# A decoder layer on eight cores: squares, folded weights and samples' old rows moved, and half of the probability transposes given to a DMA

### Which function is being tuned?

```python
def layer(x, pool_hist, conv_hist, start_pos, mk, mv, ...):
    h = rmsnorm(x, g_mix)
    u = h @ w_in                                   # 1024 -> 1536
    a, val, gate = u[..., :512], u[..., 512:1024], u[..., 1024:]
    glu = val * jax.nn.sigmoid(gate)
    a_ext = jnp.concatenate([pool_hist, a], axis=1)     # 15 old rows of each sample
    g_ext = jnp.concatenate([conv_hist, glu], axis=1)   # 30 old rows of each sample
    ya = pool_mixer(a_ext, start_pos, pool_map_w, pool_map_b, pool_scale)
    yb = conv_mixer(g_ext, conv_dw_w, conv_dw_b, conv_ln_g, conv_ln_b)
    x = x + jnp.concatenate([ya, yb], axis=-1) @ w_out
    x = x + cross_attn(rmsnorm(x, g_attn), mk, mv, w_q, w_o)   # 4 heads, 256 memory tokens
    h = rmsnorm(x, g_ffn)
    x = x + (jax.nn.silu(h @ w_gate) * (h @ w_up)) @ w_down    # 2816 hidden
```

### What was edited?

`samph` and `samp` (the sums over the samples' old rows) go from the last tile's mixer to the fourth tile's, `samp` in two halves; their loads leave ahead of the last tile's load, and the four `w_qt` loads follow in the fourth tile's pool stage. Several `sq`, `tree` and `sum` steps, `silu` of the last tile and one output product move. Groups with an odd number are transposed by a DMA on SP from `Pb` straight into `PT`, so neither TensorE nor ScalarE takes part. The first tile's second half is loaded by ScalarE's queue. The samples' last products are spaced wider.

```diff
@@ -151,6 +151,8 @@
                 yield "v", t, c
             yield "ev", t, c
             yield "tanh", t, c
+            if (t, c) == (0, 3):
+                yield "sq", "n1", 2, 0
             yield "glu", t, c
             if t == 0 and c % 2 == 1:
                 yield "shift", 0, c // 2
@@ -159,12 +161,11 @@
             if (t, c) == (0, 1):
                 yield "load", "x2"
     yield "cw", 3
-    yield "sq", "n1", 2, 0
     yield "sq", "n1", 2, 1
     for t in range(2):
         for c in range(4):
             yield "a", t, c
-            if (t, c) == (0, 3):
+            if (t, c) == (0, 0):
                 yield "tree", "n1", 2
             if (t, c) == (1, 1):
                 yield "sum", "n1", 2
@@ -245,7 +246,7 @@
             yield "sq", "n1", 3, 1
         if j == 3:
             yield "tree", "n1", 3
-        if j == 5:
+        if j == 7:
             yield "sum", "n1", 3
             yield "rs", "n1", 3
     yield "cvq", 2, 0
@@ -278,6 +279,8 @@
         if c == 1:
             yield "ln", 2
     yield "silu", 2
+    yield "samph",
+    yield "samp", 0
     for c in range(4):
         yield "a", 3, c
         yield "ae", 3, c
@@ -285,14 +288,16 @@
             yield "pm", 2
         if c == 2:
             yield "pme", 2
+    yield "samp", 1
     yield "pool", 3
-    yield "sq", "n1", 4, 0
-    yield "sq", "n1", 4, 1
     for j in range(8):
         yield "wo", 2, j
-        if j == 2:
+        if j == 1:
+            yield "sq", "n1", 4, 0
+            yield "sq", "n1", 4, 1
+        if j == 3:
             yield "tree", "n1", 4
-        if j == 4:
+        if j == 5:
             yield "sum", "n1", 4
             yield "rs", "n1", 4
             yield "sq", "n2", 0, 0
@@ -307,7 +312,6 @@
 
 def last_steps():
 
-    yield "samph",
     yield "a", 4, 0
     yield "ae", 4, 0
     yield "a", 4, 1
@@ -335,24 +339,24 @@
             yield "pme", 3
     yield "sq", "n2", 1, 0
     yield "sq", "n2", 1, 1
-    yield "samp",
     yield "tree", "n2", 1
-    for j in range(4):
+    for j in range(5):
         yield "wo", 3, j
     yield from conv_steps(4)
     yield "sum", "n2", 1
-    for j in range(4, 8):
+    for j in range(5, 8):
         yield "wo", 3, j
-        if j == 5:
+        if j == 6:
             yield "lnsum", 4
             yield "ln", 4
             yield "rs", "n2", 1
         if j == 7:
             yield "h2", 0, 0
             yield "h2", 0, 1
-    yield "silu", 4
     for i in range(4):
         yield "fk", i
+        if i == 1:
+            yield "silu", 4
         yield "h2", 0, 2 + i
     yield "pm", 4
     yield "pme", 4
@@ -363,6 +367,11 @@
         yield "h2", 1, j
         if j < 2:
             yield "h2", 0, 6 + j
+        if j == 2:
+            yield "sq", "n2", 2, 0
+            yield "sq", "n2", 2, 1
+        if j == 7:
+            yield "tree", "n2", 2
 
 
 def attn_steps():
@@ -376,9 +385,10 @@
             yield "pn", u - 1
         if u == 17:
             yield "pv", 2, 6
-            yield "pv", 2, 7
         if u >= 2:
             yield "tr", u - 2
+        if u == 17:
+            yield "pv", 2, 7
         if u < 16:
             yield "ex", u
         if 6 <= u < 17:
@@ -390,15 +400,11 @@
             yield "n2ssum",
             yield "rs", "n2s", 0
             yield "h2s",
-            yield "sq", "n2", 2, 0
-            yield "sq", "n2", 2, 1
         if u == 3:
-            yield "tree", "n2", 2
-        if u == 4:
             yield "sum", "n2", 2
             yield "rs", "n2", 2
             yield "sq", "n2", 3, 0
-        if u == 5:
+        if u == 4:
             yield "sq", "n2", 3, 1
         if u in (5, 6):
             for k in range(4):
@@ -440,7 +446,7 @@
     out += [(("s_sum",), 2.5), (("s_gap",), 3.0), (("s_soft",), 1.5), (("s_gap",), 3.0)]
     out += [(("s_v", i), 1.7) for i in range(32)]
     out += [(("s_o",), 2.0), (("s_gap",), 3.0), (("s_oT",), 1.0), (("s_gap",), 3.0)]
-    return out + [(("s_w", i), 1.2) for i in range(8)] + [(("s_xs",), 0.0)]
+    return out + [(("s_w", i), 2.0) for i in range(8)] + [(("s_xs",), 0.0)]
 
 
 def ffn_steps():
@@ -566,6 +572,7 @@
         d_gu = [sig("ld_gu%d" % j, 16) for j in range(NJ)]
         d_dn = [sig("ld_dn%d" % j, 16) for j in range(4)]
         d_xf = [sig("ld_xf%d" % i, 16) for i in range(2)]
+        d_tr = [sig("ld_transposed%d" % i, 16) for i in range(2)]
         d_sm = [sig("ld_sample%d" % i, 16) for i in range(4)]
         s_x2 = {t: sig("st_x2_%d" % t, 16) for t in (1, 2, 4)}
         s_y = [sig("st_y%d" % i, 16) for i in range(2)]
@@ -839,7 +846,7 @@
                     for hh in range(2):
                         group(("sc", u, hh), lambda b: b,
                               [(h2[tt % 2][:, k, 128 * i:128 * i + 128], Kp[:, k, 512 * hh:512 * hh + 512]) for k in range(8)])
-                elif what == "tr":
+                elif what == "tr" and st[1] % 2 == 0:
                     u = st[1]
                     e.wait_ge(*dv.at(("Pb", u)))
                     b = bank(("tr", u)).bitcast(BF16)
@@ -849,7 +856,9 @@
                 elif what == "pv":
                     _, tt, j = st
                     if j == 0:
-                        e.wait_ge(*ac.at(("PT", 4 * tt + 3)))
+                        e.wait_ge(*ac.at(("PT", 4 * tt + 2)))
+                        for i in range(2):
+                            e.wait_ge(*d_tr[i].at(4 * tt + 2 * i + 1))
                         if tt == 0:
                             e.wait_ge(*ac.at(("Vp", 3, 1, 0)))
                             e.wait_ge(*dv.at(("Vp", 3, 1, 1)))
@@ -949,6 +958,7 @@
                 e.activation(out=dst, in_=dst, func=AF.Exp, scale=-0.5).then_inc(*ac.up(st))
 
             load(d_con, 0, con, con_d)
+            load(d_x[0][1], 0, X[0][:, 4:8, :], xtile(x_d, 0, 4, 8))
             use(EXP)
             e.wait_ge(*d_con.at(0))
             for st in steps():
@@ -1276,18 +1286,19 @@
                         *dv.up(("free",) + st, ("at", t, c)))
                 elif what == "samph":
                     e.wait_ge(*d_sp.at(0))
+                    e.wait_ge(*d_sc.at(0))
                     for i in range(4):
                         w = POOL_W[i]
                         e.tensor_reduce(out=hsum[:, i, :], in_=spv[:, i, :, 16 - w:15], axis=AX.X, op=ALU.add).then_inc(*dv.up(("hs", i)))
                 elif what == "samp":
-                    e.wait_ge(*d_sc.at(0))
-                    for c in range(4):
+                    cs = (2 * st[1], 2 * st[1] + 1)
+                    for c in cs:
                         e.tensor_tensor(out=scv[:, c], in0=scv[:, c], in1=ccol(C_CW + 31 * c, 30).unsqueeze(1).to_broadcast([128, NS, 30]),
                                         op=ALU.mult).then_inc(*dv.up(("scw", c)))
-                    for c in range(4):
+                    for c in cs:
                         e.wait_ge(*dv.at(("scw", c)))
                         e.tensor_reduce(out=hcon[:, c, :], in_=scv[:, c], axis=AX.X, op=ALU.add).then_inc(*dv.up(("hc", c)))
-                    for c in range(4):
+                    for c in cs:
                         e.wait_ge(*dv.at(("hc", c)))
                         e.tensor_scalar(out=hcon[:, c, :], in0=hcon[:, c, :], scalar1=ccol(C_CB + c), scalar2=None,
                                         op0=ALU.add).then_inc(*dv.up(*([("hcb", c)] + ([("samp",)] if c == 3 else []))))
@@ -1387,7 +1398,7 @@
                     e.reciprocal(out=s[:, 12:16], in_=s[:, 8:12]).then_inc(*dv.up(("rc", u)))
                     e.wait_ge(*dv.at(("rc", u)))
                     if u >= 3:
-                        e.wait_ge(*mm.at(("tr", u - 3)))
+                        e.wait_ge(*(d_tr[(u - 3) // 2 % 2].at(u - 3) if u % 2 == 0 else mm.at(("tr", u - 3))))
                     e.tensor_tensor(out=Pb[u % 3].rearrange("p (h m) -> p h m", h=4), in0=P[u % 3].rearrange("p (h m) -> p h m", h=4),
                                     in1=s[:, 12:16].unsqueeze(2).to_broadcast([128, 4, 256]), op=ALU.mult).then_inc(*dv.up(("Pb", u)))
                 elif what == "pv":
@@ -1578,7 +1589,7 @@
                             e.tensor_tensor(out=dpl[:, i, 384:400], in0=tmp16, in1=an, op=ALU.subtract).then_inc(*gp.up(("pool", t, i)))
                         e.wait_ge(*gp.at(("pool", t, i)))
                         e.wait_ge(*gp.at(("pool_" if t in (0, 4) else "pool", t, i)))
-                        if t == 4 and i == 3:
+                        if t == 3 and i == 1:
                             e.wait_ge(*dv.at(("samp",)))
                             e.wait_ge(*mm.at(("kv", 1, 3)))
                             for r in range(8, 12):
@@ -1640,7 +1651,8 @@
             load_gu(29, 33)
             e.wait_ge(*dv.at(("Pb", 15)))
             load_gu(33, 37)
-            e.wait_ge(*mm.at(("tr", 15)))
+            e.wait_ge(*mm.at(("tr", 14)))
+            e.wait_ge(*d_tr[1].at(15))
             load_dn(0)
             e.wait_ge(*s_x2[2].at(0))
             load_gu(37, 44)
@@ -1670,8 +1682,7 @@
```

(15 more changed lines are left out.)

### What did one profiled run look like?

One profiled execution on the slowest core, in us unless ns is written; L12 is line 12 of the kernel. 1 busy time (PEld: TensorE's weight loads), 2 busy tenths in 40 slices (PEclk: granted clock), 3 DMA queues, 4 the chain that ended last, 5 costly groups with the idle time before them and its releaser, 6 DMA issues.

```text
span 862.6 us, 15703 instructions; the slowest of 8 cores (851.5 to 862.6 us)
## 1 busy us (share of the span) xinstructions
PE 810.8 (94%) x5180; PEld 449.7 (52%) x5197; DVE 505.2 (59%) x1008; ACT 319.1 (37%) x548; POOL 213.7 (25%) x304
## 2 busy tenths in 40 slices
PE   2989999998698999999999999999999999999995
PEld 1445656555454444445555555555555555555552
DVE  2586657587567996732124898577966841243212
ACT  2346464774628645311122231334114312223111
POOL 2148764658187000321000111001110110000000
PEclk9999999999899999999999999999999999999998
DMA  8948784604836802899984588533874643000101
GB/s 200 189 120 227 137 186 124 230 2 94 131 66 95 150 1 57 160 199 210 169 146 74 86 147 175 96 49 51 169 160 62 96 92 128 1 1 40 41 1 77
DMA packets 34799, 95.72 MB, mean 111 GB/s; under 512 B 4352, under 2 KB 10240, under 8 KB 32768
## 3 DMA queue, kind: packets, MB, share of 16 engines
q0 software_dynamic: 22608, 52.05, 39.5%
q1 hardware_dynamic: 11248, 39.03, 13.7%
q10 hardware_dynamic: 864, 3.64, 1.2%
HBM read 121.84 MB, written 17.23 MB: 161 GB/s over the span
## 4 chain that ended last, share of the span: by engine, by line
PE 82%; DMA 8%; DVE 5%; issue 2%; ACT 1%; SPq 1%; DVEq 0%; POOL 0%; ACTq 0%; POOLq 0%
PE ps L719 53%; PE ps L875 18%; PE ps L762 9%; DMA arena<-x 4%; DVE arena L1157 3%; DMA arena<-w_qt 2%; PE ps L773 1%; DMA arena<-arena 1%; DMA arena<-w_o 1%; SPq L1671 1%; PE ps L847 1%; DVE arena L1181 0%; ACT arena L987 0%; DVE arena L1183 0%; PE ps L818 0%
## 5 line engine op out<-in xcount | busy, mean ns | idle before, releaser
L719 PE MATMUL ps<-arena 128*128 128x416 bf16 (+3 forms) x2785 | 507.8, 341 | 10.3 <-DVE arena L1183 4.0
L719 PEld LDWEIGHTS ps<-arena 128*128 128x128 bf16 x2802 | 268.2, 98 | 238.9 <-issue 13.7
L875 PE MATMUL ps<-arena 128*128 128x416 bf16 (+1 forms) x880 | 156.5, 338 | 0.0
L1133 ACT ACTIVATE arena<-ps 128x416 f32<-128x416 f32 (+1 forms) x110 | 56.6, 514 | 235.3 <-PE ps L719 169.0
L1412 DVE TENSOR_TENSOR arena<-ps,arena 128x416 bf16<-128x416 f32 (+1 forms) x110 | 64.6, 587 | 132.9 <-PE ps L719 109.5
L875 PEld LDWEIGHTS ps<-arena 128*128 128x128 bf16 x880 | 85.7, 98 | 66.8
L1157 DVE SCALAR_TENSOR_TENSOR arena<-arena 128x416 bf16<-128x416 f32 (+9 forms) x160 | 97.2, 659 | 20.4 <-ACT arena L949 20.4
L762 PE MATMUL ps<-arena 128*128 128x416 bf16 (+1 forms) x480 | 90.9, 346 | 18.7 <-DVE arena L1190 17.4
L1472 DVE SCALAR_TENSOR_TENSOR arena<-arena 128x256 f32<-128x256 bf16 x252 | 104.5, 478 | 3.2 <-DMA arena<-ck 2.9
L762 PEld LDWEIGHTS ps<-arena 128*128 128x128 bf16 x480 | 47.4, 100 | 60.0 <-issue 26.3
L1552 POOL TENSOR_TENSOR arena<-arena 128x430 f32<-128x430 f32 (+7 forms) x50 | 50.6, 1012 | 55.8 <-DVE arena L1275 28.7
(11 more groups left out here) (118 smaller groups left out, 527.8 us busy)
## 6 DMA issues: line engine op xcount, KB each, us to landing
arena<-w_gu POOLq DMA_DIRECT2D x44, 256.0 KB, 15.5
arena<-arena SPq DMA_DIRECT2D x40, 223.0 KB, 5.7
arena<-ck POOLq DMA_DIRECT2D x32, 256.0 KB, 4.7
arena<-cv POOLq DMA_DIRECT2D x32, 256.0 KB, 4.5
y<-arena SPq DMA_DIRECT2D x8, 832.0 KB, 7.0
arena<-x SPq DMA_DIRECT2D x3, 1664.0 KB, 11.6
arena<-w_down POOLq DMA_DIRECT2D x2, 2048.0 KB, 52.7
arena<-x SPq DMA_DIRECT2D x4, 832.0 KB, 9.8
```

Source lines behind the costliest of these rows:

```text
L719: ins = e.matmul(out=out, lhsT=l, rhs=r, start=(n == 0), stop=(n == len(pairs) - 1))
L875: ins = e.matmul(out=b[:, 0:n], lhsT=dn[j][:, 128 * d:128 * d + 128], rhs=inter[:, j, 0:n], start=(j == 0), stop=(j == NJ - 1))
L1133: e.activation(out=sgv[:, 0:n], in_=psf(key)[:, 0:n], func=AF.Silu).then_inc(*ac.up(("free",) + key, ("sg", f, j)))
```

### How long did it take before?

| | us |
|---|---|
| median of 3 runs | 866.63 (863.68 to 867.22) |
| profiled execution, its own time | 864.23 |
| span of its slowest core | 862.6 |
| TensorE (PE) busy | 810.8 |
| VectorE (DVE) busy | 505.2 |
| ScalarE (ACT) busy | 319.1 |
| GpSimd (POOL) busy | 213.7 |

### What did the forecast say?

The prediction took TensorE as the bound, busy for 810.8 of 862.6 us. Gains of together 16 us, against 3 us lost to the last DMA transpose, led to a forecast of 853 us, range 843 to 865.

### Did it help?

The edit cost 1.5% of the run time.

The changed kernel takes 878.68 us where the kernel before takes 865.15: the ratio is 1.0148, with a 95% interval of 1.011 to 1.0186. Slower by about 1.5%. One run of 1022.4 us, in which the cores of one die had a low granted clock (0.81 to 0.83 against 0.98 on the others), stands, like its kind in the experiments, in the median but in no ratio and no difference in us, and without it the changed kernel takes 878.51 us (876.87 to 878.86), 13.4 us more than before.

What follows compares the result with a forecast made beforehand.

Steps and rivals of the forecast that it cites:

- Removed waits and work: Waits and work taken from TensorE, from folded key weights to squares moved out of the first attention steps: together 16 us gained.
- folded key weights requested earlier: Folding of the keys: w_qt loads leave some 40 us earlier, part of the wait reappears at w_o; 6 us gained.
- an earlier tree of squares: Waits for trees of squares, 4.0 us: the third tile's tree comes three steps earlier; 2.5 us gained.
- transposes taken off TensorE: Attention: eight of sixteen groups of transposes leave TensorE, at 0.45 us before the next matmul each; 3.6 us gained.
- spaced products of the samples: Samples' last products: wider spacing removes the wait of 2.1 us for w_o; 2 us gained.
- smaller moves: One more output product ahead of the last convolution, and squares moved out of the first attention steps; two us gained.
- The last DMA transpose: Last probabilities, at the end of attention: landing estimated at 7 to 8 us, so TensorE goes on at 370; 3 us lost.
- The earlier transposes have two attention steps, about 14 us, to land.: Attention, DMA transposes before the last: about 14 us of time to land, with no loss counted for them.
- The strongest way to the other side: Each of the eight DMA transposes takes over 20 us and holds up a buffer or product; kernel ends at 880 us.
- Any slowdown at all: Whole kernel slower: chance 0.10, against 0.82 for faster by over 0.5% and 0.08 for within 0.5%.
- Loading the first tile through two queues: Load of the first tile: two queues move the same bytes, so nothing is gained.

### Why was the prediction wrong?

**The outcome and its cause.** The kernel got slower by 13.4 us (ratio 1.0148) because the DMA transposes of probabilities share the DMA engines with the feed-forward weight loads. Three of the eight landed 15.6 to 24.0 us after their issue where a quiet one takes 3.0, and TensorE stood still for 24.0 + 8.2 = 32.2 us. The other changes gained 15.0 us and could not make up for it. With every transpose put back on TensorE and all else left as changed, the kernel took 848.07 us, 0.9821 of the kernel before. With the DMA transposes alone added to the kernel before it took 889.91 us, 1.0303. With the weight loads held until the transposes had landed, the waits for the transposes fell to 1.0 us and the kernel took 860.07, still 11.8 us more than with the transposes on TensorE, of which about 6 are a wait for the down-projection's weights, which then came later.

**Removed waits and work: 16 us. Near in sum, with luck in the terms.** The prediction counted 6 us for folded key weights requested earlier, 2.5 for an earlier tree of squares, 3.6 for transposes taken off TensorE, 2 for spaced products of the samples and 2 for smaller moves. Without the 3.6 that is 12.4, and with the transposes on TensorE the gain was 15.0 us. The terms themselves were off more than their sum: by the average of the eight cores, 10.9 us were gained before attention's first transpose and 4.1 in attention. Behind attention nothing was gained, where the prediction had 2 us for the spaced products; their wait of 2.1 us is gone, but the time isn't shorter. The 3.6 us were never seen: no kernel with DMA transposes was as fast as the one without. The keys' folding, at a clock of 0.79 with 6.2 us of waits for its weights, ran at 1.00 with none. The prediction kept back part of this gain for the next weights in the same ring, and TensorE waited only 0.4 us for them.

**The last DMA transpose: 3 us lost. Mis-sized by four.** The prediction took 5.7 us, the landing of other SBUF copies, and added a little for the loads beside it, to get 7 to 8. It landed after 15.6 us, and TensorE waited 13.2 us where it had waited 1.4: 12 us lost. The number borrowed was a median over forty copies, and a median doesn't say what happens beside loads. In the kernel before, eight of the forty were issued in a row from 62.6 to 67.4 us:

```profile
L1671 SPq DMA_DIRECT2D arena<-arena x8: 542/606/662, 62.6 to 67.4; - x8
...
DMA to landing us min/median/max: 14.2/15.4/16.0
```

They landed after 14.2 to 16.0 us. So the trace of the kernel before already had copies of that size that landed as late as the last transpose did.

**"The earlier transposes have two attention steps, about 14 us, to land." This step failed.** The prediction gave them that slack and put their cost at nothing, without looking at what else was in flight then. Twenty loads of 256 KB each leave at 249.7 in one go, and the transposes issued at 256.7 and 265.3 took 19.6 and 24.0 us. One held a buffer that the normalisation needed (8.2 us of TensorE's time), one the first product (10.8 us). In the kernel before, the same twenty loads stand beside the start of attention, in the stretch from 262 to 300 us with a DMA share of 0.88, so it could have been read beforehand:

```profile
264.33 10.64 POOL L1509 DMA_DIRECT2D arena<-w_gu  x20
```

**The strongest way to the other side.** The prediction named a transpose of over 20 us for each of the eight, and 880 us. Its time came close, 878.68, but in part by luck: three were late and not eight, and only one of them by more than 20 us. Any slowdown at all was given a chance of 0.10; with the loads' stretch looked at, it belonged far higher.

**Loading the first tile through two queues: nothing.** TensorE began at 14.47 us in place of 14.80, a difference too small to tell. Right.

**Why small pieces crawl.** A transpose is 1056 packets in the trace, for 256 KB. A plain copy in pieces of 256 bytes landed as late (19.2 to 20.0 us beside loads, 877.79 us for the kernel), while a plain copy of the same bytes with 144 packets landed after 7.9 to 9.0 us and the kernel took 857.38. So the transposing isn't the cost; most of it is many packets that take turns with the loads', whose 20 x 144 packets are 1.8 KB each (5.24 MB / 2880). The trace shows the turns: from 266 to 270 us, with a transpose and the loads in flight, each of the two queues moved 335 packets, and from 280 to 285 us 448. The Trainium skill says the like in "DMA: Bandwidth & Descriptors", section "Queues, rings and completion order": each engine "round-robins between the queue rows it has work for", at the granularity of packets. The trace agrees as far as equal counts go, 335 and 335; how many packets go in one turn it doesn't show. At the pace of 84 packets in a us from 266 to 270, 1056 packets take an estimated 12.6 us (1056 / 84), while 141 of the 144 packets of a copy in large pieces moved within 4 us, from 262 to 266. Before the first packet of a copy another 4 to 5 us pass beside the loads, with large pieces as with small, and their cause stays open.

### What carries over to other kernels?

Before work of a compute engine is handed to a DMA, look at which transfers are in flight at each of its places, and cost it by a landing beside such transfers, not by a median: here 3.0 us became 15.6 to 24.0, and the copies behind a median of 5.7 reached 16.0. A transfer of many small packets with a product waiting for it belongs in a quiet stretch, or the bulk loads have to be sent in bursts behind it, and then the last of those loads has a due time of its own (6.1 us of waiting for the down-projection's weights here). Fewer and larger pieces help where the layout allows them: 144 packets in place of 1040 brought the landing from 19 or 20 us to 8 or 9. And a saving of 3.6 us on TensorE is a small stake against waits of 8 to 13 us each, so parts of a change are worth timing one by one.

### What did the hardware show that I had not expected?

- A DMA transpose of 128x1024 bf16 lands in 3.0 us in a quiet stretch, where 5.7 us is the median of the forty other SBUF copies of nearly that size, taken over quiet and busy stretches (3.5 to 16.0 us). The instruction itself costs the SP queue 1.2 us, and up to 6.5 us beside the loads; a plain copy of the same bytes in pieces of 256 bytes costs it 0.59, in pieces of 2 KB 0.47.
- Five loads of 256 KB, issued 4.9 and 0.9 us before it, are enough to bring it from 3 to 8.7 and 11.9 us.
- The queues of the loads and of the transposes moved packets one for one (335 and 335 from 266 to 270 us), not byte for byte (0.61 and 0.09 MB).
- After TensorE's gap of 10.8 us its clock is at the lower level, 1.2 GHz, for some 5 us, and then full: the product that began at 289.73 shows (PE busy is the second number, the granted clock follows POOL's)

```profile
289.70:295.00 5.30, 5.27 (x14) 1.87 (x15) 0.75 (x2) 0.00 (x0) 0.00 (x0) 0.53 0.00 0
295.00:304.20 9.20, 9.20 (x44) 4.19 (x43) 7.82 (x18) 1.43 (x7) 0.00 (x0) 1.00 0.01 2
```

Its 55 matmuls in 14.47 us would take 12.2 at the pace of 32 in 7.07 us at full clock, so the gap cost another 2.3 us beyond its own length.
